# Attention products with the exponentials as the stationary side

### Which function is being tuned?

```python
sc = (jnp.einsum('bqhd,bkhd->bhqk', qn, k_nope)
      + jnp.einsum('bqhr,bkr->bhqk', qr, k_rope)).astype(jnp.float32) * scale
...
sc = jnp.where(mask[None, None], sc, NEG_INF)
p = jax.nn.softmax(sc, axis=-1).astype(v.dtype)
return jnp.einsum('bhqk,bkhd->bqhd', p, v)
...
return o @ w_o
```

### Which lines change?

The `pv` step swaps the sides. Each 128x128 part of the exponential block is loaded as stationary side, and the values of the key block with a column of ones appended (129 columns) are the moving side. The result has queries on the partitions, 128 value columns and the row sum in column 129; two such parts share a bank. The first matmul into a bank also moves a block of zeros, to open the second half of it. A new step `even` on VectorE takes the reciprocal of the sums of two parts (128x2) and scales each part by a scalar per partition into bf16. A new step `turn` multiplies these by the identity on TensorE, which brings features back on the partitions, and VectorE evicts the result. The accumulators now rotate over three banks, and the pieces and turns over two instead of one.

```diff
-    for name, ids in (..., ("s", (0, 1, 2)), ("o", (3, 4)), ("l", (5, 6)), ("m7", (7,))):
+    for name, ids in (..., ("s", (0, 1, 2)), ("o", (3, 4, 5)), ("m7", (6, 7))):
...
         put(("pv", hd, qt, kb))
-        if kb == 4 * qt + 3:
-            after += [("inv", hd, qt, ch) for ch in range(4)] + [("outp", hd, qt)]
-        if after:
-            put(after.pop(0))
-    put(*after)
+        if turns and i >= turns[0][0]:
+            put(turns.pop(0)[1])
+        if kb == 4 * qt + 1:
+            put(("even", hd, qt, 0))
+        elif kb == 4 * qt + 3:
+            put(("even", hd, qt, 1))
+            turns.append((i + 2, ("turn", hd, qt)))
+    put(*[st for _, st in turns])
...
+        def values(hd):
+            return B.at((hd % 2) * HSLOT + 12 * K, 16 * VW).rearrange("p (b n) -> p b n", b=16)
+        def values_first(hd):
+            at = (hd % 2) * HSLOT // 2 + 6 * K
+            v = B.view[BF16]
+            return bass.AP(v.tensor, v.offset + at, [list(v.ap[0]), [HSLOT - at, 2], [1, 129]])
+        def flat_out(hd, qt, qb=0, n=4):
+            return E.at(8 * K + ((hd * NTT + qt) % 2) * K + qb * 256, n * 128)
...
                     pe.wait_ge(*dve_done.at(("read", ("vh", hd, kb // 4))))
                     pe.wait_ge(*act_done.at(st))
-                    p = pt(p_slot[st])[:, c0:TT]
-                    q.matmul(bank(o, c0), HB(hd, 3, kb * 128, 128), p, start=first, stop=last)
-                    q.matmul(bank(l, c0), ones, p, start=first, stop=last).then_inc(*pe_done.up(st))
+                    for qb in range(c0 // 128, 4):
+                        o = ("o", hd, qt, qb // 2)
+                        if kb == 0 and qb % 2 == 0:
+                            bank_free(o)
+                        lo = (qb % 2) * 129
+                        p = pt(p_slot[st])[:, qb * 128:(qb + 1) * 128]
+                        if kb == 0 and qb % 2 == 0:
+                            ins = q.matmul(bank(o, 0, 258), p, values_first(hd), start=True, stop=False)
+                        else:
+                            ins = q.matmul(bank(o, lo, lo + 129), p, values(hd)[:, kb, 0:129], start=False,
+                                           stop=(qb % 2 == 1 and kb == 4 * qt + qb))
+                    ins.then_inc(*pe_done.up(st))
+                elif kind == "turn":
+                    _, hd, qt = st
+                    bank_free(st)
+                    for qb in range(4):
+                        pe.wait_ge(*dve_done.at(("read", ("o", hd, qt, qb // 2))))
+                        ins = q.matmul(bank(st, qb * 128, (qb + 1) * 128), flat_out(hd, qt, qb, 1), ident,
+                                       start=True, stop=True)
+                    ins.then_inc(*pe_done.up(st))
...
-                elif kind == "inv":
-                    ...
-                    ins = q.reciprocal(out=rs2[:, ch * 128:(ch + 1) * 128],
-                                       in_=bank(("l", hd, qt), ch * 128, (ch + 1) * 128))
-                elif kind == "outp":
-                    ...
-                    q.tensor_tensor(out=As(*st[1:]), in0=bank(o), in1=rs2, op=ALU.mult)...
+                elif kind == "even":
+                    ...
+                    dve.wait_ge(*pe_done.at(("pv", hd, qt, 4 * qt + 2 * half + 1)))
+                    q.reciprocal(out=inv, in_=bank(o, 128, 258)[:, ::129]).then_inc(*dve_done.up(("inv", hd, qt, half)))
+                    dve.wait_ge(*dve_done.at(("inv", hd, qt, half)))
+                    for i in range(2):
+                        ins = q.tensor_scalar(out=flat_out(hd, qt, 2 * half + i, 1),
+                                              in0=bank(o, i * 129, i * 129 + 128), scalar1=inv[:, i:i + 1],
+                                              scalar2=None, op0=ALU.mult)
+                    ins.then_inc(*dve_done.up(("read", o)))
+                elif kind == "turn":
+                    evict(st, As(*st[1:]))
```

More of the change, by code:

```diff
@@ L26 @@
 K = 1024
+VW = 130
+HSLOT = 12 * K + 16 * VW * 2
 C_ATTN = 0
@@ L116, in plan @@
     bk = Banks()
-    for name, ids in (("mb", range(6)), ("nb", (6, 7)), ("s", (0, 1, 2)), ("o", (3, 4)), ("l", (5, 6)), ("m7", (7,))):
+    for name, ids in (("mb", range(6)), ("nb", (6, 7)), ("s", (0, 1, 2)), ("o", (3, 4, 5)), ("m7", (6, 7))):
         bk.ring(name, ids)
@@ L128, in put @@
                 bk.take("mb", st)
-            elif kind in ("qr", "qn", "kn", "qj", "vh"):
+            elif kind in ("qr", "qn", "kn", "qj", "vh", "turn"):
                 bk.take(ring["main"], st)
@@ L133, in put @@
             elif kind == "pv" and st[3] == 0:
-                bk.take("o", ("o",) + st[1:3])
-                bk.take("l", ("l",) + st[1:3])
+                bk.take("o", ("o",) + st[1:3] + (0,))
+                bk.take("o", ("o",) + st[1:3] + (1,))
             steps.append(st)
@@ L274, in plan @@
     look = 2
-    pieces, after = [], []
+    pieces, turns = [], []
     for j in range(look):
@@ L319, in build_once @@
     cst_d = dram("cst", [128, C_NCOL], F32)
-    cb_d = dram("cb", [128, 256], F32)
+    cb_d = dram("cb", [128, 384], F32)
     win_d = dram("w_in", [8, 128, 8 * 3 * 128], F32)
@@ L345, in build_once @@
         A = Mem("A", 32 * K)
-        B = Mem("B", 32 * K)
+        B = Mem("B", 2 * HSLOT + 2 * VW)
         W1 = Mem("W1", 4 * K)
@@ L353, in build_once @@
         cst = Mem("cst", 4 * C_NCOL)
-        cb = Mem("cb", 512)
+        cb = Mem("cb", 768)
         sq = Mem("sq", 4 * K)
@@ L387, in build_once @@
         Jm = cb.at(256, 128)
+        ident = cb.at(512, 128)
         def bank(product, lo=0, hi=TT, p0=0, p1=128):
@@ L427, in build_once @@
         wuvv = wuv.rearrange("p (k n) -> p k n", k=2)
-        RTk = B.at(26 * K, TT)
+        RTk = B.at(HSLOT + 10 * K, TT)
         def RTv(hd, tt):
@@ L445, in raw @@
         def raw(tt, c, n=1):
-            return (E.at(c * 2 * K, n * TT, F32), B.at((16 + 2 * c) * K, n * TT, F32))[tt % 2]
+            return (E.at(c * 2 * K, n * TT, F32), B.at(HSLOT + 2 * c * K, n * TT, F32))[tt % 2]
         def HB(hd, r, lo, n, p0=0, p1=128):
-            return B.at((4 * (hd % 2) + r) * 4 * K + 2 * lo, n, BF16, p0, p1)
+            return B.at((hd % 2) * HSLOT + r * 4 * K + 2 * lo, n, BF16, p0, p1)
+        def values(hd):
[6 more added lines that the diff above has]
+            return E.at(8 * K + ((hd * NTT + qt) % 2) * K + qb * 256, n * 128)
         def pt(i):
             return E.at(i * K, TT)
-        rs2 = sq.at(0, TT, F32)
         def nsrc(nm, c, n=1):
@@ L465, in ninv @@
         def ninv(nm):
-            return {"lq": B.at(28 * K, TT, F32), "lk": B.at(30 * K, TT, F32)}.get(nm[0], rsb.at(0, TT, F32))
+            return {"lq": B.at(HSLOT + 11 * K, TT, F32), "lk": B.at(HSLOT + 13 * K, TT, F32)}.get(nm[0], rsb.at(0, TT, F32))
         N_CHUNKS = {"lq": 3, "lk": 2}
@@ L541, in tensor @@
                             src = As(k, tt)
-                            pe.wait_ge(*dve_done.at(("read", ("o", k, tt))))
+                            pe.wait_ge(*dve_done.at(("read", ("turn", k, tt))))
                         ins = q.matmul(bank(st), wv[:, k, :], src, start=(k == 0), stop=(k == 7))
@@ L882, in vector @@
                         q.memset(HB(st[1], 2, tt * TT, TT, 64, 128), 0.0).then_inc(*dve_done.up(st + (tt,)))
+                    q.memset(values(st[1])[:, :, 128:129], 1.0).then_inc(*dve_done.up(st + ("ones",)))
                     if st[1] == 0:
+                        q.memset(B.at(2 * HSLOT, VW), 0.0).then_inc(*dve_done.up("zero block"))
                         dve.wait_ge(*dve_done.at(("sc", ("lk", 2), 1)))
@@ L901, in vector @@
                 elif kind == "vh":
-                    evict(st, HB(st[1], 3, st[2] * TT, TT))
-                elif kind == "inv":
[L904 to L907, removed]
-                    ins = q.reciprocal(out=rs2[:, ch * 128:(ch + 1) * 128],
-                                       in_=bank(("l", hd, qt), ch * 128, (ch + 1) * 128))
-                    ins.then_inc(*dve_done.up(("read", ("l", hd, qt)) if ch == 3 else st))
-                elif kind == "outp":
[L912 to L915, removed]
+                    dve.wait_ge(*pe_done.at(st))
+                    q.tensor_copy(out=values(st[1])[:, 4 * st[2]:4 * st[2] + 4, 0:128],
+                                  in_=bank(st).rearrange("p (b n) -> p b n", b=4)).then_inc(*dve_done.up(("read", st)))
+                elif kind == "even":
+                    _, hd, qt, half = st
+                    o = ("o", hd, qt, half)
+                    n = hd * NTT + qt
+                    inv = hal.at(((2 * n + half) % 4) * 8, 2, F32)
+                    if n >= 2:
+                        dve.wait_ge(*pe_done.at(("turn", (n - 2) // NTT, (n - 2) % NTT)))
+                    dve.wait_ge(*pe_done.at(("pv", hd, qt, 4 * qt + 2 * half + 1)))
[8 more added lines that the diff above has]
+                    evict(st, As(*st[1:]))
         def gpsimd(q):
@@ L927, in load_win @@
```

(5 more changed lines are left out.)

### What does the profiler show before the change?

One profiled execution on the slowest core, in us unless ns is written; L12 is line 12 of the kernel. 1 busy time (PEld: TensorE's weight loads), 2 busy tenths in 40 slices (PEclk: granted clock), 3 DMA queues, 4 the chain that ended last, 5 costly groups with the idle time before them and its releaser, 6 DMA issues.

```text
span 1696.2 us, 22456 instructions; the slowest of 8 cores (1692.3 to 1696.2 us)
## 1 busy us (share of the span) xinstructions
PE 1597.1 (94%) x7551; PEld 733.1 (43%) x7704; DVE 1191.0 (70%) x1864; ACT 566.6 (33%) x1009; POOL 81.4 (5%) x112
## 2 busy tenths in 40 slices
PE   5899999999999999887899999999999999999996
PEld 2344444344444444333444444444444444444442
DVE  2876666777779977653866666655678777777767
ACT  3211133322222222444355555563332222222233
POOL 0000000302000000000000000010000000000000
PEclk9999999999999999999999999999999999999998
DMA  9622303222132312010000000050311131312104
GB/s 178 149 38 34 80 1 62 39 68 50 25 50 38 56 26 38 1 15 7 6 6 6 6 6 6 1 88 1 61 30 24 25 60 25 54 28 48 25 1 198
DMA packets 28302, 70.32 MB, mean 41 GB/s; under 512 B 1696, under 2 KB 2976, under 8 KB 27168
## 3 DMA queue, kind: packets, MB, share of 16 engines
q0 software_dynamic: 25024, 47.78, 17.8%
q1 hardware_dynamic: 3168, 21.11, 3.6%
HBM read 108.27 MB, written 8.39 MB: 69 GB/s over the span
## 4 chain that ended last, share of the span: by engine, by line
PE 84%; DVE 8%; issue 3%; ACT 3%; DMA 2%; DVEq 0%; ACTq 0%; another core or an unknown queue 0%; SPq 0%; POOLq 0%
PE ps L552 31%; PE ps L567 17%; PE ps L526 9%; PE ps L543 6%; PE ps L646 3%; PE ps L632 3%; PE ps L645 3%; PE ps L630 3%; PE ps L582 2%; PE ps L515 2%; PE ps L601 2%; DVE sb_sq L908 1%; DMA sb_h<-xT 1%; ACT sb_sq L666 1%; PE ps L619 1%
## 5 line engine op out<-in xcount | busy, mean ns | idle before, releaser
L552 PE MATMUL ps<-sb_A,sb_W 128*128 128x512 bf16 x2760 | 629.2, 379 | 6.8 <-DVE sb_B L837 2.8
L552 PEld LDWEIGHTS ps<-sb_A,sb_W 128*128 128x128 bf16 x2816 | 273.5, 98 | 342.0 <-issue 16.3
L567 PE MATMUL ps<-sb_B,sb_W 128*128 128x512 bf16 x1379 | 328.1, 379 | 5.5 <-DVE sb_B L837 4.0
L755 DVE TENSOR_TENSOR sb_h<-ps,sb_h 128x512 f32<-128x512 f32 x384 | 259.7, 688 | 69.9 <-PE ps L543 41.1
L697 ACT ACTIVATE sb_E<-sb_E,sb_cst 128x512 f32<-128x512 f32 x176 | 127.0, 722 | 424.1 <-DVE sb_E L829 424.1
L567 PEld LDWEIGHTS ps<-sb_B,sb_W 128*128 128x128 bf16 x1408 | 137.4, 98 | 171.1 <-issue 5.8
L823 DVE TENSOR_SCALAR sb_E<-sb_Dg,sb_cst 128x512 f32<-128x512 f32 x176 | 86.1, 489 | 155.7 <-ACT sb_Dg L693 155.5
L526 PE MATMUL ps<-sb_A,sb_W 128*128 128x512 bf16 x752 | 171.0, 386 | 11.1 <-DMA sb_W<-w_in 10.4
L693 ACT COPY sb_Dg<-ps 128x512 f32<-128x512 f32 x176 | 101.9, 579 | 175.6 <-PE ps L552 172.7
L719 ACT ACTIVATE sb_E<-ps 128x512 bf16<-128x512 f32 x192 | 114.5, 597 | 103.6 <-PE ps L632 102.4
L829 DVE SCALAR_TENSOR_TENSOR sb_E<-sb_Dg,sb_cst,sb_E 128x512 f32<-128x512 f32 x176 | 132.8, 754 | 18.7 <-DVE sb_E L826 0.5
(11 more groups left out here) (85 smaller groups left out, 1076.6 us busy)
## 6 DMA issues: line engine op xcount, KB each, us to landing
sb_W<-w_up POOLq DMA_DIRECT2D x44, 512.0 KB, 5.3
sb_W<-w_down POOLq DMA_DIRECT2D x10, 1024.0 KB, 10.7
sb_W<-w_in POOLq DMA_DIRECT2D x8, 768.0 KB, 9.0
sb_h<-xT SPq DMA_DIRECT2D x3, 2048.0 KB, 12.7
outT<-sb_h SPq DMA_DIRECT2D x3, 2048.0 KB, 7.1
sb_h<-xT SPq DMA_DIRECT2D x4, 512.0 KB, 8.6
sb_W<-w_out POOLq DMA_DIRECT2D x1, 2048.0 KB, 17.9
sb_W<-w_o POOLq DMA_DIRECT2D x8, 256.0 KB, 9.9
```

Of the source, the lines that this page charges most:

```text
L552: ins = q.matmul(bank(st), wv[:, k, half, :], As(k, tt), start=(k == 0), stop=(k == 7))
L567: ins = q.matmul(bank(st), dn_slot(gi)[:, j - GROUPS[gi][0], oc * 128:(oc + 1) * 128], ab(j, tt), start=((gi, j) == todo[0]), stop=((gi, j ...
L755: q.tensor_tensor(out=H(oc, tt), in0=bank(product), in1=H(oc, tt), op=ALU.add).then_inc(*dve_done.up(("read", product)))
```

### How long did it take before?

| what | value |
|---|---|
| median of 3 runs | 1702.02 us (1698.14 to 1825.79) |
| the profiled execution's own time | 1698.23 us |
| its span, slowest core | 1696.2 us |
| TensorE matmuls busy | 1597.1 us (94%) |
| VectorE busy | 1191.0 us (70%) |
| ScalarE busy | 566.6 us (33%) |
| TensorE in the chain that ended last | 84% |
| attention, 824 to 1154 us: TensorE / VectorE / ScalarE busy | 310.58 / 221.13 / 174.61 us |
| granted TensorE clock there | 1.00 |

### What was predicted before the run?

TensorE was taken to bound the attention stretch: 117 us of products become 62 + 3.5 (openings) + 7.2 (turns), 73 us, 44 us less. With waits cancelling, 1,700 us becomes 1,657 us, range 1,645 to 1,682.

### Faster or slower?

Run time went down by 3.6%.

The changed kernel takes 1639.11 us (median of 4 runs, 1638.95 to 1639.21) against 1701.34 us before (median of 4): ratio 0.964, 95% interval 0.9621 to 0.9659, 62.2 us less. In some runs the cores of a die were granted a lower clock and took longer (the 1825.79 us in the table of before is one): such runs stand in the medians given here, which moves them by at most 0.7 us, and not in the ratios.

A forecast was written before the change was run, and what follows sets the result against it.

The forecast's parts named there:

- the columns, 44 us forecast: TensorE in the attention stretch: both products' 117 us become 73 us with products, openings and turns, 44 us less.
- the weight loads hide: New products on TensorE: 128-column matmuls with their own loads start 56 ns apart; at 57 ns the products cost 62 us.
- The counter-case: Loads of fresh stationary blocks do not hide: 0.11 us per matmul, products 120 us, kernel near 1715 us; slower: 0.07.
- 10.6 us of old waits: TensorE's waiting before a query tile, 10.6 us, should mostly go.
- 8 us of new ones: Some 8 us of new TensorE waits, ScalarE being slower on the diagonal with two activations per block.
- cancel: TensorE's old waits of 10.6 us that mostly go and some 8 us of new waits offset each other.
- accumulators that rotate over three banks: Reason given for why most of the 10.6 us of waiting before a query tile should go.
- VectorE's new work: VectorE loses 112.7 us of wide reciprocals and gains some 60 us of small scalings and 32 evictions.
- off the path: Claim that VectorE, with some 60 us of new work for 112.7 us lost, does not bound the kernel.
- The forecast's sum of columns, 1,657 us: Whole kernel: 1,700 us less the 44 us saved on TensorE, with waits cancelling; faster by over 2%: 0.74.

### Why was the prediction right and wrong?

**Main cause: fewer columns moved by TensorE, plus waits for VectorE that went away.** The kernel became 62.2 us faster (1701.34 to 1639.11 us); the forecast was 43 us, and the time fell below its range of 1,645 to 1,682. The attention stretch went from 325.7 to 263.4 us. By the distances between matmul starts, 45.3 us of that are streaming and 17.0 us are waits (23.6 before, 6.7 after). When the products of the changed kernel were made to move 146,304 columns more, with loads and banks as they were, the kernel took 1698.26 us, 59.2 us more: the columns set the price. When the kernel before kept its products and lost three of its four wide reciprocals per query tile, it took 1684.36 us, 15.4 us less: VectorE's long epilogue had made most of the waits.

**Right: the columns, 44 us forecast, 45.3 found.** Before, the two products moved 2 x 139,264 = 278,528 columns. Now products, openings and turns move 1,024 x 129 + 64 x 258 + 128 x 128 = 164,992. The 113,536 that went would be 47.8 us at 0.2156 us per 512; the forecast took off a little for matmuls that start 57 and not 54 ns apart.

**Right: the weight loads hide.** The forecast read this off the value projection of the kernel before, which already loaded a new block for every 128 columns, 56 ns apart. In the changed kernel products and turns start 57 ns apart. The counter-case, loads that do not hide at 0.11 us per product, did not happen. The Trainium skill, page "TensorE: Matmul & The Clock Gate", section "Back-to-back issue gap", gives about 81 ns as the sustained spacing of load and matmul pairs at 128 columns; this trace does not agree, and the measurement decides. By that figure (an estimate) the 1,088 products and 128 turns would cost about 98 us.

**Wrong: the waits, where the forecast said that 10.6 us of old waits and 8 us of new ones "cancel".** This is the step that failed: it put the waits at nothing, and they were 17.0 us net. Both sides were mis-sized.

- *Old waits, 23.6 us and not 10.6.* The forecast took one row, the idle time before the product with the values. By the starts of the matmuls the waits for accumulators were 10.6 us, and another 10.7 us were waits before projections of the next head, which the forecast left out. Part of those was the single bank for all projections: at each of seven head boundaries TensorE stood for 0.77 us until the projection before was evicted, while VectorE had been idle until that eviction began. These 5.4 us stayed when three of four wide reciprocals were left out; about 4.6 us of the others went. Further, the idle column starts at a matmul's modelled end, about 165 ns after the next one could have started: a wait shown as 1.30 us is 1.46 us by the starts. The Trainium skill, page "Perfetto Trace Analysis", section "Tensor Engine Instruction (MATMUL, LD_WEIGHTS)", says that TensorE's end times are computed, not observed; the trace agrees, with 512-column matmuls recorded as 379 ns long that start 216 ns apart.
- *New waits, 2.4 us and not 8.* The forecast took ScalarE for the slower engine on the diagonal. Such a wait appears only at the seven head boundaries, 0.34 us each; one of 0.18 us stood there before. ScalarE itself sat idle 66.1 us ahead of its 512-column exponentials, nearly all of it waiting for scores. The projections of the next head between the blocks leave it time: of the 6.7 us of waits after the change, 3.0 lie in the last head, which has no such projections.

**Partly wrong: the reason for the waits that went.** The forecast gave it as accumulators that rotate over three banks. In the kernel before, leaving out three of four wide reciprocals, with products and banks as they were, took the wait for accumulators from 10.6 us to nothing: VectorE's long epilogue had made it. Yet in the changed kernel two accumulator banks cost 35.4 us (1674.46 us), as every query tile, which now fills two banks, then waits for the scaling of the one before. The bank does not explain the gain over before, but the new order cannot do without it.

**Off the path: VectorE's new work.** Forecast 60 us; measured 39.0 for scalings, 10.2 for small reciprocals, 21.2 for evictions of turns, 70.4 us. That replaces 112.7 us of wide reciprocals and 21 us of the old final multiply, which the forecast did not count. That VectorE is "off the path" is true only as it is now. With the wide reciprocals put back as mere load the changed kernel took 1683.4 us; with one bank for projections and turns, 1676.88 us; with both, 1740.17 us, slower than before the change. In a block TensorE now spends 0.43 + 0.23 us where it spent 0.86, and the turn is one more step that has to wait for VectorE, so less matmul work is left to cover a wait; that this is the reason is argued from the waits of turns and projections, not tried by itself. The forecast's sum of columns, 1,657 us, would have been 83 us off for a version that kept those two.

What stays open is how the 17.0 us divide between the short epilogue, the second projection bank and the third accumulator bank. The shorter epilogue by itself took 15.0 us out of the old stretch, and 5.4 us of the 8.6 us of waits that it left were for the one projection bank. But no other bank was tried in the old kernel, and in the new one the edits interact.

### What carries over to other kernels?

Where a matmul against a matrix of ones only makes row sums, swapping sides and appending one column to the other operand nearly halves the columns that the products move; a load per 128 columns is free here as long as the trace shows such pairs 56 to 57 ns apart. Count TensorE's waits by the distance between starts, over all lines of the stretch, not by the idle time of one row. When the product gets shorter, check that the other engine's epilogue and the number of banks still cover it: each alone cost 35 to 44 us here, and two of them together more than the whole gain.

### What did the hardware show that I had not expected?

- The edits that delay TensorE do not add: 44.3 us for the wide reciprocals, 37.8 us for the missing bank, 101.1 us for both. Some 12 of the 19 us by which both exceed the sum are the clock. With both, the granted clock averaged 0.94 in the stretch, and with the reciprocals alone 0.98: it fell from the upper of its two levels (2.4 GHz) to the lower (1.2 GHz) for some microseconds at a time, after TensorE had stopped for VectorE two or three times in close succession. By estimate, from matmuls of 128 columns 107 ns apart instead of 56, that cost 18 and 6 us. With one bank alone it stayed 1.00, with 46.3 us of waits of 0.9 us and less in most cases.
- A weight load is recorded as 98 ns long, yet loads and matmuls of 129 columns follow each other every 57 ns.
- Small VectorE operations from PSUM are not cheap in proportion: 346 ns for scaling 128 columns against 682 ns for evicting 512.
